# Last projection of a two-block network: three-chunk beats over 6 KB weight buffers, and seven of eleven second weight sums made by an adding transfer

### Which function is being tuned?

```python
def second_block(x, ..., norm_ffn, w_gate, w_up, w_down):
    ...
        h = rms_norm(x, norm_ffn[l])
        x = x + (jax.nn.silu(h @ w_gate[l]) * (h @ w_up[l])) @ w_down[l]
```

### Which lines change?

The first two products (P1 and P2) no longer use the 8 KB buffers with four rows and units of two chunks, but the 6 KB buffers 12 to 15 with three rows and units of three chunks; the order of the activation splits on ScalarE and VectorE is laid out anew for these units. One unit (three chunks) is split during `fu20` in place of three (six chunks). From the fifth triple on (j >= 4), the sum T2 is not made by VectorE but by an adding transfer from SBUF to SBUF, issued by GpSimd one triple behind the adding transfer from HBM.

```diff
-EARLY_UNITS = 8, 10, 12
+EARLY_UNITS = (10,)
+BY_TRANSFER = 4
...
-    plan_block(0, 0, 4, in_turn)
-    plan_block(1, 0, 4, in_turn)
     three = slots[-3:]
     small = []
     for i in range(12, 16):
         over = [s for s in three if slot_kb[s.i] < slot_kb[i] + 6 and slot_kb[i] < slot_kb[s.i] + 8]
         held[i] = max(over, key=lambda s: s.number)
         small.append((held[i].number, i))
-    in_turn = itertools.cycle((9, 10, 11, *(i for _, i in sorted(small))))
+    small = [i for _, i in sorted(small)]
+    plan_block(0, 0, iter(small))
+    plan_block(1, 0, iter(small))
+    in_turn = itertools.cycle((9, 10, 11, *small))
...
         def weight_sums(j):
             b11, b12, b21 = (triples[j].ap[:, q, :] for q in range(3))
             dve.wait_ge(*at(("added", triples[j].number)))
-            dve.tt(b11, b12, b11, ALU.add).then_inc(*mark("dve_down", ("T2", j)))
+            if j < BY_TRANSFER:
+                dve.tt(b11, b12, b11, ALU.add).then_inc(*mark("dve_down", ("T2", j)))
             dve.wait_ge(*at(("T2", j)))
             dve.tt(b21, b11, b21, ALU.add).then_inc(*mark("dve_down", ("T4", j)))
...
         for u, unit in enumerate(units):
             if u >= len(EARLY_UNITS):
                 unit_low(*unit)
...
-            if 10 <= u < 10 + FK:
-                weight_sums(u - 10)
+            if u == 7:
+                low_of(S3, 1)
+                low_of(A22, 1)
+                weight_sums(1)
+            if u in (8, 9, 10):
+                weight_sums(u - 6)
+                low_of((S2, S3, A22)[u - 8], 2)
...
-        for s in triples:
+        def second_by_transfer(j):
+            s = triples[j]
+            pool.wait_ge(*at(("added", s.number)))
+            pool.dma_add(s.ap[:, 0, :], s.ap[:, 1, :]).then_inc(*mark(f"w_two{s.i}", ("T2", j), by=16))
+
+        for j, s in enumerate(triples):
             add_weights(s, s.ap[:, 1, :])
+            if j > BY_TRANSFER:
+                second_by_transfer(j - 1)
+        second_by_transfer(FK - 1)
         for s in sums_last:
             add_weights(s, s.ap)
...
-        in_front = slots[:first_triple - 3] + slots[first_triple:first_triple + 1] + slots[first_triple - 3:first_triple] + slots[first_triple + 1:]
+        in_front = slots[:first_triple - 4] + slots[first_triple:first_triple + 1] + slots[first_triple - 4:first_triple] + slots[first_triple + 1:]
```

More of the change, by code:

```diff
@@ L59 @@
 FFN_TURN = 11, 15, 27, 33
-EARLY_UNITS = 8, 10, 12
-S2_HIGH, S3_HIGH, A22_HIGH = (7, 10, 12, 14), (8, 11, 13, 15), (9, 11, 13, 16)
-S1_HIGH, S4_HIGH = (17, 18, 19, 20), (21, 22, 23, 24)
+EARLY_UNITS = (10,)
+BY_TRANSFER = 4
 class Issued:
@@ L561, in _build, with unit, plan_block @@
     units, hi_of = [], {}
[L563 to L570, removed]
+    holds_cell = {(D0 - 1 - x) % 8: D0 - 1 - x for x in range(8)}
+    def unit(s, ready):
+        a = 3 * (len(units) % 3)
+        chunks = range(len(CH), len(CH) + s.nk)
+        for q, c in enumerate(chunks):
+            CH.append((s, q))
+            hi_of[c] = CHH[:, (a + q) * 512:(a + q + 1) * 512]
+        cells = range(a, a + s.nk)
         before = [holds_cell[x] for x in cells if x in holds_cell]
         holds_cell.update((x, chunks[-1]) for x in cells)
[L573 to L581, removed]
+        units.append((chunks, s.ap, s.low, CHH[:, a * 512:(a + s.nk) * 512].rearrange("p (k n) -> p k n", n=512), before, ready))
+    def plan_block(h, n0, turns, add_row=None):
+        for k in range(0, FK, 3):
+            m = min(3, FK - k)
             s = plan_slot(next(turns), down_rows[:, h, k:k + m, n0:n0 + 512], m, 512, 3)
@@ L584, in plan_block @@
                 s.more = down_rows[:, h, k:k + m, add_row:add_row + 512]
-            for q in range(0, m, 2):
-                unit(s, q, min(2, m - q), next(pair_cells), ("added", s.number) if s.more is not None else None)
-    plan_block(0, 0, 4, in_turn)
-    plan_block(1, 0, 4, in_turn)
+            unit(s, ("added", s.number) if s.more is not None else None)
     three = slots[-3:]
@@ L605, in _build @@
         triples.append(s)
[L606 to L609, removed]
+        unit(s, ("T4", j))
+    plan_block(0, 0, in_turn, add_row=512)
+    plan_block(1, 512, in_turn)
     sums_last = [s for s in slots if s.more is not None][FK:]
@@ L2242, in scalar @@
         gates_done = ("full", "fu20", 1)
+        first_done, second_done = ("", "done", D0 + FK - 1), ("", "done", D0 + 2 * FK - 1)
         for u, unit in enumerate(units):
+            if u == 2:
+                act.wait_ge(*at(("a", FT - 1)))
             if u >= len(EARLY_UNITS):
                 unit_high(*unit)
[L2246 to L2252, removed]
+            if u == 1:
+                high_of(A12, 0, gates_done)
+            if u == 2:
+                high_of(A12, 1)
+                high_of(A12, 2)
+            if u == 3:
+                high_of(A12, 3)
+                high_of(S2, 0, ("S4", FK - 1))
+                high_of(S3, 0)
+            if u == 4:
+                high_of(S2, 1)
+            if u == 6:
+                high_of(A22, 0, first_done)
+            if u == 7:
+                high_of(S3, 1)
+                high_of(A22, 1)
+            if u in (8, 9, 10):
+                high_of((S2, S3, A22)[u - 8], 2)
+            if u in (11, 12, 13):
+                high_of((S2, S3, A22)[u - 11], 3)
+            if u in (14, 15, 16, 17):
+                high_of(S1, u - 14, second_done)
+            if u in (18, 19):
+                high_of(S4, 2 * u - 36)
+                high_of(S4, 2 * u - 35)
     def vector(dve):
@@ L3174, in vector @@
                 unit_low(*unit)
[L3175 to L3182, removed]
-                add_on("P1", 0, 0)
-            if u == 16:
+            if u == 2:
+                first_low(FK - 3)
+                low_of(A12, 0)
+                first_low(FK - 2)
+                first_low(FK - 1)
+            if u == 3:
+                for n in (1, 2, 3):
+                    low_of(A12, n)
+            if u == 4:
+                weight_sums(0)
+            if u == 5:
+                low_of(S2, 0)
+                low_of(S3, 0)
+            if u == 6:
+                add_on("P1", 0, 0)
+                low_of(A22, 0)
+                low_of(S2, 1)
+            if u == 7:
+                low_of(S3, 1)
+                low_of(A22, 1)
+                weight_sums(1)
+            if u in (8, 9, 10):
+                weight_sums(u - 6)
+                low_of((S2, S3, A22)[u - 8], 2)
+            if u in (11, 12, 13):
+                weight_sums(u - 6)
+                low_of((S2, S3, A22)[u - 11], 3)
+            if u in (14, 15, 16):
+                weight_sums(u - 6)
+            if u == 14:
                 add_on("P2", 0, 0, left=True, done=True)
-            if u == 24:
+            if u in (15, 16, 17, 18):
+                low_of(S1, u - 15)
+            if u == 19:
                 add_on("P6", 1, 0, bank="P1")
-            if u == 27:
+            if u == 20:
+                low_of(S4, 0)
+                low_of(S4, 1)
+            if u == 21:
                 add_on("P7", 1, 0)
                 add_on("P4", 1, 0, done=True)
-            if u == 28:
+                low_of(S4, 2)
+            if u == 22:
+                low_of(S4, 3)
                 add_on("P7", 1, 1)
-            if 10 <= u < 10 + FK:
-                weight_sums(u - 10)
-            if u == 33:
+            if u == 24:
                 add_on("P5", 1, 1, bank="P1", done=True)
-            if u == 34:
                 add_on("P5", 0, 1, bank="P1")
```

### What did one profiled run look like?

How to read it: one execution, slowest core, us unless ns; L and a number is a source line. 1 busy time by engine, 2 the same in 40 slices (tenths; PEclk the granted TensorE clock), 3 DMA queues, 4 the chain that set the end, 5 groups by cost and what they waited for, 6 DMA issues and landing times.

```text
span 1562.7 us, 20064 instructions
## 1 busy us (share of the span) xinstructions
PE 1526.2 (98%) x7806; PEld 1236.8 (79%) x7806; DVE 1062.1 (68%) x1719; ACT 855.4 (55%) x1465; POOL 265.8 (17%) x337
## 2 busy tenths in 40 slices
PE   9999999999999999999999999999999999999999
PEld 8877777788877888888877766888878988888777
DVE  4267977765469999899877687574676333344895
ACT  5278776544555888888854434334544333332542
POOL 1000014531244100000073111111101000122220
PEclk9999999999999999999999999999999999999999
DMA  6222122114647999999943111031122232322895
GB/s 235 64 81 75 62 63 73 55 55 151 216 162 224 367 421 421 421 421 418 329 180 108 54 55 54 28 105 58 55 81 81 81 108 81 108 90 90 259 240 175
DMA packets 84897, 250.30 MB, mean 160 GB/s; under 512 B 7584, under 2 KB 10048, under 8 KB 72512
## 3 DMA queue, kind: packets, MB, share of 16 engines
q1 hardware_dynamic: 71488, 216.27, 38.4%
q0 software_dynamic: 6688, 17.85, 4.2%
q10 hardware_dynamic: 6624, 14.88, 2.5%
HBM read 236.39 MB, written 12.60 MB: 159 GB/s over the span
## 4 chain that ended last, share of the span: by engine, by line
PE 81%; DVE 12%; DMA 3%; ACT 3%; issue 1%; POOL 0%; SPq 0%; DVEq 0%; POOLq 0%; ACTq 0%
PE bank L114 72%; PE bank L117 5%; PE bank L123 4%; DVE low L145 2%; DVE REST L135 1%; DMA slot<-in_w_down 1%; DVE REST L145 1%; DVE REST L148 1%; ACT REST L126 1%; DVE AL L135 1%; DVE REST L157 1%; DVE REST L154 1%; DVE REST L141 1%; ACT REST L129 1%; ACT CHH L129 1%
## 5 line engine op out<-in xcount | busy, mean ns | idle before, releaser
L135 DVE TENSOR_TENSOR low<-slot,CHH 128x1024 fp32r<-128x1024 f32 (+2 forms) x293 | 315.9, 1120 | 63.3 <-ACT CHH L129 62.2
L129 ACT ACTIVATE CHH<-slot 128x1024 fp32r<-128x1024 f32 (+2 forms) x293 | 273.1, 966 | 106.6 <-PE bank L114 32.4
L145 DVE SCALAR_TENSOR_TENSOR low<-slot,smalls,CHH 128x512 fp32r<-128x512 f32 (+1 forms) x232 | 178.4, 798 | 204.5 <-ACT CHH L129 204.2
L129 ACT ACTIVATE CHH<-slot,smalls 128x512 fp32r<-128x512 f32 (+1 forms) x232 | 156.1, 702 | 172.3 <-PE bank L114 88.5
L114 PE MATMUL bank<-AH,CHH 128*128 128x512 f32 (+1 forms) x640 | 248.5, 388 | 0.2 <-DVE AL L135 0.2
L114 PE MATMUL bank<-AL,CHH 128*128 128x512 f32 (+1 forms) x640 | 242.8, 379 | 0.0
L114 PE MATMUL bank<-AH,low 128*128 128x512 f32 (+1 forms) x640 | 242.6, 379 | 0.0
L114 PE MATMUL bank<-CHH,AH 128*128 128x512 f32 x512 | 215.7, 421 | 3.8 <-DVE low L145 2.8
L114 PE MATMUL bank<-low,AH 128*128 128x512 f32 x512 | 201.1, 393 | 0.0
L114 PE MATMUL bank<-CHH,AL 128*128 128x512 f32 x512 | 200.7, 392 | 0.0
L114 PE MATMUL bank<-CHH,XTF 128*128 128x512 f32 x512 | 161.3, 396 | 1.9 <-DVE REST L132 1.0
(11 more groups left out here) (196 smaller groups left out, 2459.5 us busy)
## 6 DMA issues: line engine op xcount, KB each, us to landing
slot<-in_w_in SPq DMA_DIRECT2D x35, 1024.0 KB, 5.2
slot<-in_w_exp_gate SPq DMA_DIRECT2D x32, 1024.0 KB, 11.6
slot<-in_w_exp_up SPq DMA_DIRECT2D x32, 1024.0 KB, 11.3
slot<-in_w_exp_down SPq DMA_DIRECT2D x32, 1024.0 KB, 11.5
slot<-in_w_gate SPq DMA_DIRECT2D x10, 1024.0 KB, 5.0
slot<-in_w_up SPq DMA_DIRECT2D x10, 1024.0 KB, 5.1
slot<-in_w_out SPq DMA_DIRECT2D x8, 1024.0 KB, 6.0
slot<-in_xkv SPq DMA_DIRECT2D x8, 1024.0 KB, 5.4
```

Source lines behind the costliest of these rows:

```text
L129: return self.e.activation(out, in_, ACT.Copy, scale=scale) if self.e else Issued()
L135: return self.e.tensor_tensor(out, a, b, op) if self.e else Issued()
L145: return self.e.scalar_tensor_tensor(out=out, in0=a, scalar=s, in1=b, op0=op0, op1=op1) if self.e else Issued()
```

### How fast was the old version?

| what | us |
|---|---|
| time, median of 3 (lowest to highest) | 1567.71 (1567.52 to 1567.80) |
| time of the profiled execution | 1564.57 |
| span of the profiled execution | 1562.7 |
| TensorE busy over the span | 1526.2 |
| VectorE busy over the span | 1062.1 |
| ScalarE busy over the span | 855.4 |
| last projection on TensorE, start of its first matmul | 1447.32 |
| last projection, TensorE's last matmuls end | 1559.4 |
| matmuls of the last projection, 7 x 11 x 6 | 462 |

### Faster or slower?

New time over old: 1.0050, so close to no change.

| | before | after |
|---|---|---|
| time, median of 6 runs each | 1567.76 us (1566.67 to 1570.80) | 1575.26 us (1572.52 to 1576.58) |
| ratio, 95% interval | | 1.0050 (1.0038 to 1.0062) |
| span of the profiled execution | 1562.7 us | 1573.2 us |
| VectorE busy over the span | 1062.1 us | 1056.5 us |
| TensorE, first matmul of the last projection | 1447.32 | 1451.41 |

What follows compares the result with a forecast made beforehand. TensorE was taken to bound the last projection, with 7.2 us to be won, all before 1496. The terms -6 + 2.8 + 7 summed to +3.8, so 1571.5 us, range 1563 to 1580.

Steps and rivals of the forecast that it cites:

- slower as the likeliest case: Whole kernel: slower by over 0.2%, chance 0.48, against 0.25 within 0.2% and 0.27 faster by over 0.2%.
- The beats win 6 us.: Last projection before 1496: 6 KB buffers, freed after three chunks, let the fourth triple load about 7 us earlier; -6 us.
- The late start costs 2.8 us.: Start of the last projection: first load waits for fu20's first half, TensorE starts near 1449.6; +2.8 us in the sum.
- The transfers cost 7 us.: DMA engines: seven SBUF transfers bring 10.6 us into a stretch with little room; some 7 us shows in P5.
- What VectorE saves doesn't matter.: VectorE in the last projection: the seven times 0.7 us it saves did not hold TensorE; no gain counted.

Runs made afterwards that it cites:

- the beats alone: Changed kernel with all eleven T2 sums made by VectorE again and no SBUF transfers: 1566.48 us, ratio 1.0000 to the kernel before.
- the start put right: Changed kernel without SBUF transfers, buffer overlap counted with 4 KB so the first unit's buffer waits for fg20 only: 1564.13 us, ratio 0.9974 to the kernel before.
- the idle transfers: Changed kernel, T2 by VectorE, seven adding transfers of dead constants into three places, 94% of the bytes, none waited for: 1571.75 us, ratio 1.0038 to the kernel before.
- idle transfers into two and three places: Changed kernel, T2 by VectorE, seven transfers of dead constants into two or three places in turn: 1572.37 us (1.0030) and 1571.75 us (1.0038).

### Why was the prediction right, and which terms were off?

The main cause of the slowdown is the seven adding transfers from SBUF to SBUF, and most of what they cost is their load on DMA engines that had no room (a DMA share of 1.01 before the change). With the T2 sums back on VectorE, and all else as in the changed kernel, the time was 1566.48 us against 1566.49 for the kernel before, so the transfers make all of the net loss of 7.5 us. And transfers of the same kind and 94% of the size that nothing waited for made a ratio of 1.0038 (1.0026 to 1.0049), some 6 us of them.

- **Direction and size.** Forecast were 1571.5 us, 1563 to 1580, and slower as the likeliest case; measured were 1575.26 us against 1567.76. The forecast change, +3.8 us, is half of the measured +7.5. The signs of all three terms were right. The price of the transfers was near, the beats' win was counted too high. The place was wrong: the forecast put the transfers' cost at P5, and the traces show it among the triples. That the term came out near is in part luck.
- **"The beats win 6 us."** Right for the triples, too high on the whole. With the beats alone and the start put right, the ratio was 0.9974 (0.9963 to 0.9986), 4.1 us won. The loss that the forecast was after did go: from 7.2 us in P1, P2 and the triples to about 1 us, in that kernel's trace and in that of the beats alone. What the term left out is P5: the new beats reach it sooner and its weights, which had had only 1.7 us to spare, don't keep up. P5 and P3 lost 4.2 us in that trace (a wait of 2.23 us and a granted clock of 0.66 behind it) and 1.9 us in that of the beats alone, against 0.1 us before.
- **"The late start costs 2.8 us."** Right in mechanism: the first 6 KB buffer lies over one that the first half of fu20 holds, its load could go out at 1443.53 only, and load (4.43 us), high part (1.50) and low part (1.77) ran one behind the other while TensorE waited 2.47 us. Counting the buffers by the 4 KB they hold took off 0.26% without the transfers and 0.22% with them, 4.1 and 3.4 us, each give or take some 2.4 us; so the term may have been too small, but 2.8 us isn't excluded. Beside the gap, the granted clock was 0.80 up to 1455 and 0.96 to 1460 after it, part of the time at 1.2 in place of 2.4 GHz. With the beats alone the same gap (2.56 us) was followed by a granted clock of 1.00, so that part is not paid in every execution.
- **"The transfers cost 7 us."** 7.8 us by the two ratios with and without them (1.0050 and 1.0000), 6.7 us when they were added to the kernel before (1.0043). The price from rows was near: 1.5 us of all 16 engines for each was estimated, 10.6 us for seven, and the adding queue took 9.0 us more. But the forecast had it show at P5, as weights that come too late. With the transfers added to the kernel before, the triples lost 11.0 us in place of 4.5 and P5 and P3 nothing; in the changed kernel the triples lost 7.9 us, in place of 0.1 to 0.6 without the transfers, and P5 and P3 3.9 us, which lies within the 1.9 to 4.2 us without them.
- **"What VectorE saves doesn't matter."** VectorE was busy 5.6 us less, and the ratio with transfers was worse in each pair of runs. Nothing in the runs shows that TensorE gained from it. In place of the sums VectorE waited for the transfers (waits of VectorE in the kernel after: us in total, times, longest), and its longest wait, for the fifth triple's T2, held the fourth triple's low part and so TensorE, 2.62 us:

```profile
DVE slot L135 <- DMA slot<-slot: 12.6, 6, 3.9
```

- **Load, or T2's own longer path?** Transfers of 64 of 512 columns, with the same waits and the same place in GpSimd's line, gave 1.0003 (0.9992 to 1.0013), where the beats alone gave 1.0000 (0.9990 to 1.0009). So the waits and the order by themselves cost some 0.03%, and hardly over 0.2%. What the full-size T2 adds by being 1.6 us longer in the chain than the narrow one was not separated: 0.12% lie between the idle transfers and the real ones, and the two intervals overlap. In the traces the two ways look different: the idle transfers, which go out somewhat sooner than the real ones, cost TensorE 3.8 us in the triples and delayed P5's last weights to 1544.05, from 1534.60 with the beats alone; the real ones cost 7.9 us in the triples, much of it where VectorE waited for T2. So the load makes most of the loss, as the runs' times say, but how much of it reaches TensorE through a slower T2 and how much through later weights stays open.
- **The Trainium skill beside it.** The page "DMA: Bandwidth & Descriptors", section "Anatomy of one DMA — SWDGE (gpsimd) path", gives a fit of 2.0 us plus the bytes over 436 GB/s for one transfer from GpSimd; for 256 KB that is an estimate of 2.6 us. Here the SBUF transfer, which also adds, took 6.4 us from issue to landing at a DMA share of 1.0 and over: the fit doesn't give the time of an adding transfer on full engines. The same page, section "SWDGE vs HWDGE vs iDMA", says that each engine takes turns between the queues that the two ways of issuing feed. The idle transfers, which nobody waited for, slowed the others, and that agrees with it: SyncE's 256 KB loads took 6.9 and 7.6 us beside the idle transfers into two and three places, and 6.4 us in the changed kernel, against 5.9 and 6.1 us without any.

### What carries over to other kernels?

A sum moved from a compute engine to an adding transfer isn't free: price it in DMA engine time by what the adding queue of the trace takes for a megabyte (5.6 to 5.8 us here, twice a plain load), and add it to the DMA share of the very stretch. Where that was near 1.0, as here, the move lost 7.8 us and the 5.6 us taken off VectorE won nothing that a run shows. A sum that is made ahead of time in an engine's one line of work also holds up what stands behind it when its transfer is late. When buffers of one size are laid over buffers of another, count the bytes that the former tiles really fill, and see which product frees the first of them: here one number in that test was worth 0.2%. When products are brought forward, look at the last ones too: the time won among the triples was in part lost again at P5. And to measure a load by idle transfers, give them enough places, so that their own waits don't stand in the issuing engine's line.

### What did the runs show of the hardware?

- An adding transfer from SBUF to SBUF costs the DMA engines about as much as one from HBM: 9.0 us more in the adding queue for 1.83 MB more, an estimate of 4.9 us a MB, where the adding transfers from HBM took 5.8 (33.4 us for 5.77 MB) and plain loads 2.9. That its data never leave SBUF bought little.
- A small adding transfer lands little sooner than a large one on full engines: 32 KB took 4.8 us, 256 KB 6.4 us, an eighth of the bytes for three quarters of the time.
- In the changed kernel a gap of 2.5 us ahead of P1 and one of 2.6 us ahead of the fourth triple were each followed by a stretch with a granted clock of 0.80 and 0.68; gaps of 0.6 us, and one of 1.6 us in P5, were not. But a gap alone doesn't settle it: with the beats alone, and with transfers of 64 columns, gaps of 2.6 and 2.5 us ahead of P1 were followed by a granted clock of 1.00.
